# Up products of a ConvFFN in unsplit fp32, with 32-column weight blocks stationary in four column quarters of the array

### What does this kernel compute?

```python
h2 = rmsnorm(x, norm_pre_ffn[l])
up = causal_dwconv(h2 @ w_up[l].astype(h2.dtype), conv_f_w[l], conv_f_b[l])   # 1024 -> 5632, 3 taps
u_gate, u_val = jnp.split(up, 2, axis=-1)
y = jax.nn.gelu(u_gate, approximate=True) * u_val
x = x + rmsnorm(y @ w_down[l].astype(y.dtype), norm_post_ffn[l])              # 2816 -> 1024
```

### What was edited?

The up weights are no longer split. A block of 128 x 32 raw weights becomes the stationary operand, in the column quarter of the array that belongs to its 32 output channels, and the 66 token columns of an unsplit `g_f` move; the product comes out with channels on partitions. The turns of the up output go. Since the norm's scale now lies along the free axis, it is spread over the partitions once by a product of ones with a diagonal, and VectorE multiplies it in as it takes the group from its bank. The taps read that copy. A raw buffer of an up tile is free once TensorE has used it.

```diff
+UP_COLS = 32
...
-        g_hi = ffn("g_hi", [P, KD, M], F32R)
-        g_lo = ffn("g_lo", [P, KD, M], F32R)
+        g_f = ffn("g_f", [P, KD, M])
         yf = ffn("yf", [P, KF, OWN])
-        u_tm = [ffn(f"u_tm{s}", [P, HALF]) for s in range(2)]
+        u_s = [ffn(f"u_s{s}", [P, 4, M]) for s in range(2)]
+        ones = ffn("ones", [P, P])
+        rs_diag = ffn("rs_diag", [P, M])
+        rs_bc = ffn("rs_bc", [P, M])
...
-                if m >= TILE["down0"]:
+                if m >= TILE["up0a"]:
...
-            split_hi(TILE["up0a"])
             rms_halves(M, lambda b: bank[b][0:M, :], lambda b: (tile_done, TILE[f"out{b}b"] + 1), 0,
                        out_squared, out_half, out_ln, out_rs)
-            split_hi(TILE["up0b"])
             for b in range(2):
                 act.wait_ge(h2_turned, b + 1)
-                blocks4(bank[2 + b][:, 0:KT * M], g_hi, b).then_inc(h2_hi_ready, 1)
-            for n in range(TILE["up1a"], TILE["up2b"]):
-                split_hi(n)
+                blocks4(bank[2 + b][:, 0:KT * M], g_f, b).then_inc(h2_ready, 1)
             rms_halves(M, lambda b: x1[0:M, HALF * b:HALF * b + HALF], lambda b: (x1_ready, b + 1), 2,
                        x1_squared, x1_half, x1_ln, x1_rs)
+            act.wait_ge(rs_spread, 1)
+            A(rs_bc[:, :], bank[2][:, 0:M], ACT.Copy).then_inc(rs_bc_ready, 1)
...
-                act.wait_ge(up_turned, g + 1)
+                act.wait_ge(up_read, g + 1)
                 if g >= 2:
                     act.wait_ge(y_made, g - 1)
                 for v in range(2):
                     c = O_FFN + FPB * (4 * g + v)
-                    A(u_c[g % 2][:, v, :], bank[6 + g % 2][:, M * v + HALO:M * v + M], ACT.Identity,
+                    A(u_c[g % 2][:, v, :], u_s[g % 2][:, v, HALO:M], ACT.Identity,
                       bias=col(pv, c + FFN_TAPS), scale=col(pv, c + FFN_TAPS - 1)).then_inc(gate_tap2, 1)
 
-
-            act.wait_ge(x1_rs, 1)
+            nc.scalar.preload_act_table(ACT.Gelu_apprx_tanh)
             for g in range(N_UPG):
-                n = TILE[f"up{g}a"]
-                if 0 < g < N_UPG - 2:
-                    split_hi(n + 4)
-                if g == 1:
-                    nc.scalar.preload_act_table(ACT.Gelu_apprx_tanh)
-
-                act.wait_ge(tile_done, TILE[f"up{g}b"] + 1)
-                if g >= 2:
-                    act.wait_ge(up_turned, g - 1)
-                A(u_tm[g % 2][0:M, :], bank[4 + g % 2][0:M, :], ACT.Copy, scale=rs_c[0:M, 2:3]).then_inc(up_read, 1)
+                first_tap(g)
                 if g:
-                    first_tap(g - 1)
-                if g < N_UPG - 2:
-                    split_hi(n + 5)
-                if g >= 2:
-                    gelu(g - 2)
-            first_tap(N_UPG - 1)
-            gelu(N_UPG - 2)
+                    gelu(g - 1)
...
-            split_lo(TILE["up0a"])
...
-                dve.wait_ge(h2_hi_ready, b + 1)
-                low4(four(bank[2 + b][:, 0:KT * M]), g_hi, g_lo, b).then_inc(h2_ready, 1)
-            split_lo(TILE["up0b"])
-            split_lo(TILE["up1a"])
...
+            dve.wait_ge(x1_rs, 1)
+            V.tensor_scalar(rs_diag[0:M, :], ident[0:M, 0:M], rs_c[0:M, 2:3], None, ALU.mult).then_inc(rs_diag_made, 1)
+
+            def up_out(g):
+
+                dve.wait_ge(tile_done, TILE[f"up{g}b"] + 1)
+                if g == 0:
+                    dve.wait_ge(rs_bc_ready, 1)
+                if g >= 2:
+                    dve.wait_ge(tap0, 4 * g - 4)
+                    dve.wait_ge(gate_tap2, 2 * g - 2)
+                V.tensor_tensor(u_s[g % 2][:, :, :], bank[4 + g % 2][:, 0:KT * M].rearrange("p (a b) -> p a b", b=M),
+                                rs_bc[:, :].unsqueeze(1).to_broadcast([P, KT, M]), ALU.mult).then_inc(up_read, 1)
+
             def taps(g):
 
-                dve.wait_ge(gate_tap2, 2 * g + 2)
-                uc = u_c[g % 2]
+                uc, us = u_c[g % 2], u_s[g % 2]
+                dve.wait_ge(up_read, g + 1)
                 for v in (2, 3):
                     c = O_FFN + FPB * (4 * g + v)
-                    V.tensor_scalar(uc[:, v, :], bank[6 + g % 2][:, M * v + HALO:M * v + M], col(pv, c + FFN_TAPS - 1),
+                    V.tensor_scalar(uc[:, v, :], us[:, v, HALO:M], col(pv, c + FFN_TAPS - 1),
                                     col(pv, c + FFN_TAPS), ALU.mult, ALU.add).then_inc(value_tap2, 1)
                 for t, after in ((1, tap1), (0, tap0)):
-                    for v in range(4):
-                        src = bank[6 + g % 2][:, M * v:M * v + M]
+                    for v in (2, 3, 0, 1):
                         if t == 0:
-                            dve.wait_ge(tap1, 4 * g + v + 1)
+                            dve.wait_ge(tap1, 4 * g + (2, 3, 0, 1).index(v) + 1)
                         elif v >= 2:
                             dve.wait_ge(value_tap2, 2 * g + v - 1)
-                        V.scalar_tensor_tensor(out=uc[:, v, :], in0=src[:, t:t + OWN],
+                        else:
+                            dve.wait_ge(gate_tap2, 2 * g + v + 1)
+                        V.scalar_tensor_tensor(out=uc[:, v, :], in0=us[:, v, t:t + OWN],
                                                scalar=col(pv, O_FFN + FPB * (4 * g + v) + t), in1=uc[:, v, :],
                                                op0=ALU.mult, op1=ALU.add).then_inc(after, 1)
 
@@ -1245,19 +1242,11 @@
                 dve.wait_ge(tap0, 4 * g + 4)
                 V.tensor_tensor(yf[:, 2 * g:2 * g + 2, :], uc[:, 0:2, :], uc[:, 2:4, :], ALU.mult).then_inc(y_made, 1)
 
-            split_lo(TILE["up1b"])
             for g in range(N_UPG):
-                n = TILE[f"up{g}a"]
-                if g < N_UPG - 2:
-                    split_lo(n + 4)
+                up_out(g)
+                taps(g)
                 if g:
-                    taps(g - 1)
-                if g < N_UPG - 2:
-                    split_lo(n + 5)
-                if g >= 2:
-                    gated(g - 2)
-            taps(N_UPG - 1)
-            gated(N_UPG - 2)
+                    gated(g - 1)
...
-            def up_turn(g):
-                pe.wait_ge(up_read, g + 1)
-                if g >= 2:
-                    pe.wait_ge(tap0, 4 * g - 4)
-                else:
-
-                    pe.wait_ge((r_ready, i_ready)[g], HEADS)
-                turn4(bank[6 + g % 2], u_tm[g % 2], 0).then_inc(up_turned, 1)
+            def up_tile(psum, n, x, k0, first, last):
+
+                slot = RAW_SLOT[n]
+                pe.wait_ge(w_landed[slot], 16 * RAW_SLOT[:n + 1].count(slot))
+                for k in range(KT):
+                    for v in range(KT):
+                        for q in range(0, P, UP_COLS):
+                            c = HALF * k + P * v + q
+                            ins = MM(psum[q:q + UP_COLS, M * v:M * v + M], w_raw[slot][:, c:c + UP_COLS], x[:, k0 + k, :],
+                                     start=first and k == 0 and v == 0,
+                                     stop=last and k == KT - 1 and v == KT - 1)
+                return ins.then_inc(tile_done, 1)
 
             pe.wait_ge(mix_ready, 2)
             for g in range(N_UPG):
-                psum = bank[4 + g % 2][0:M, :]
                 if g >= 2:
                     pe.wait_ge(up_read, g - 1)
                 for b in range(2):
                     if g == 0:
                         pe.wait_ge(h2_ready, b + 1)
-                    half_tile(psum, TILE[f"up{g}" + "ab"[b]], block_of(g_hi), block_of(g_lo), KT * b, b == 0, b == 1)
-                if g:
-                    up_turn(g - 1)
-
-
-
+                    up_tile(bank[4 + g % 2], TILE[f"up{g}" + "ab"[b]], g_f, KT * b, b == 0, b == 1)
+                if g == 0:
+                    pe.wait_ge(rs_diag_made, 1)
+                    pe.wait_ge(ones_made, 1)
+                    MM(bank[2][:, 0:M], ones[0:M, :], rs_diag[0:M, :], start=True, stop=True).then_inc(rs_spread, 1)
 
             def down(g):
 
@@ -1586,8 +1577,6 @@
             pe.wait_ge(out_gained, 2)
             for g in range(N_UPG):
                 down(g)
-                if g == 1:
-                    up_turn(N_UPG - 1)
             pe.wait_ge(fold_made, 2)
             pe.wait_ge(d_squared, 1)
             MM(bank[2][:, 0:1], fold[:, :], col(ssq, 0), start=True, stop=True).then_inc(d_summed, 1)
```

More of the change, by code:

```diff
@@ L365, in layer @@
         h2_turned = sem("h2_turned")
-        h2_hi_ready = sem("h2_hi_ready")
+        ones_made = sem("ones_made")
+        rs_spread = sem("rs_spread")
+        rs_diag_made = sem("rs_diag_made")
+        rs_bc_ready = sem("rs_bc_ready")
         h2_ready = sem("h2_ready")
         up_read = sem("up_read")
-        up_turned = sem("up_turned")
         gate_tap2 = sem("gate_tap2")
@@ L537, in _ @@
             i_times_x(HEADS - 1)
+            pool.wait_ge(tile_done, TILE[f"P{HEADS - 1}"] + 1)
+            G.memset(ones[:, :], 1.0).then_inc(ones_made, 1)
         @block.scalar
@@ L1207, in _ @@
```

(5 more changed lines are left out.)

### Where does the old version spend its time?

How to read it: one execution, slowest core, us unless ns; L and a number is a source line. 1 busy time by engine, 2 the same in 40 slices (tenths; PEclk the granted TensorE clock), 3 DMA queues, 4 the chain that set the end, 5 groups by cost and what they waited for, 6 DMA issues and landing times.

```text
span 386.4 us, 4769 instructions; the slowest of 8 cores (380.6 to 386.4 us)
## 1 busy us (share of the span) xinstructions
PE 365.6 (95%) x1706; PEld 250.9 (65%) x1706; DVE 305.6 (79%) x447; ACT 245.2 (63%) x318; POOL 45.2 (12%) x78
## 2 busy tenths in 40 slices
PE   7999999999999999999999989977999999989994
PEld 4988686867778888768668667633665655545331
DVE  0665987769897805898888988999999999999721
ACT  3465653778775508778777949764567897867311
POOL 1010002040505000501404103110000000000000
PEclk9999999999999999999999999996999999999998
DMA  7993385423536110539259566868499999998961
GB/s 214 322 361 123 123 298 180 165 122 109 219 109 220 60 48 19 215 109 345 91 217 329 173 198 255 327 204 346 142 322 345 349 365 348 354 330 301 303 262 27
DMA packets 13382, 86.46 MB, mean 224 GB/s; under 512 B 1496, under 2 KB 2152, under 8 KB 3375
## 3 DMA queue, kind: packets, MB, share of 16 engines
q1 hardware_dynamic: 12649, 85.63, 63.2%
q10 hardware_dynamic: 710, 0.53, 0.5%
HBM read 85.36 MB, written 0.26 MB: 222 GB/s over the span
## 4 chain that ended last, share of the span: by engine, by line
DVE 48%; PE 37%; issue 7%; ACT 7%; ACTq 1%; POOL 0%; DVEq 0%; POOLq 0%
DVE w_lo L881 24%; PE bank L1318 6%; PE bank L1578 5%; PE bank L1313 5%; PE bank L1314 5%; DVE xc L1016 3%; DVE u_c L1237 3%; ACT w_hi L553 3%; PE bank L1388 3%; PE bank L1392 3%; PE bank L1389 3%; PE bank L1296 3%; DVE l L1040 2%; DVE f_t L996 1%; DVE pq L996 1%
## 5 line engine op out<-in xcount | busy, mean ns | idle before, releaser
L881 DVE TENSOR_TENSOR w_lo<-w_raw,w_hi 128x2048 fp32r<-128x2048 f32 x66 | 149.1, 2282 | 12.6 <-ACT w_hi L553 12.5
L553 ACT ACTIVATE w_hi<-w_raw 128x2048 fp32r<-128x2048 f32 x63 | 118.8, 1908 | 1.3 <-PE bank L1318 1.2
L1313 PE MATMUL bank<-w_hi,h_hi 128*66 128x512 f32 (+1 forms) x144 | 57.8, 401 | 0.0
L1314 PE MATMUL bank<-w_hi,h_lo 128*66 128x512 f32 (+1 forms) x144 | 56.6, 393 | 0.0
L1388 PE MATMUL bank<-h_hi,w_hi 128*128 128x512 f32 x128 | 51.4, 401 | 0.0
L1389 PE MATMUL bank<-h_lo,w_hi 128*128 128x512 f32 x128 | 50.4, 394 | 0.0
L1318 PE MATMUL bank<-w_lo,h_hi 128*66 128x512 f32 (+1 forms) x144 | 39.4, 395 | 1.8 <-DVE w_lo L881 1.8
L1313 PE MATMUL bank<-w_hi,g_hi 128*66 128x512 f32 x88 | 34.8, 396 | 0.3 <-issue 0.3
L1314 PE MATMUL bank<-w_hi,g_lo 128*66 128x512 f32 x88 | 34.6, 393 | 0.0
L1392 PE MATMUL bank<-h_hi,w_lo 128*128 128x512 f32 x128 | 32.4, 395 | 0.0
L1318 PEld LDWEIGHTS bank<-w_lo,h_hi 128*66 128x66 f32 (+1 forms) x144 | 22.6, 159 | 13.4 <-DVE w_lo L881 3.8
(11 more groups left out here) (190 smaller groups left out, 552.7 us busy)
## 6 DMA issues: line engine op xcount, KB each, us to landing
w_raw<-weights_dram SPq DMA_DIRECT2D x77, 1024.0 KB, 7.1
x_in<-x_dram SPq DMA_DIRECT2D x4, 512.0 KB, 11.3
lru_w<-lru_w_dram SPq DMA_DIRECT2D x1, 1024.0 KB, 19.5
v_own<-v_tm ACTq DMA_DIRECT2D x2, 132.0 KB
x<-x_dram SPq DMA_DIRECT2D x1, 264.0 KB
g_post<-gains_dram SPq DMA_DIRECT2D x1, 264.0 KB
g_pref<-gains_dram SPq DMA_DIRECT2D x1, 264.0 KB
valid<-there_dram SPq DMA_DIRECT2D x1, 256.0 KB, 19.5
```

The lines of the kernel that those rows point to most:

```text
L553: A(w_hi[PART_SLOT[n]][:, :], w_raw[RAW_SLOT[n]][:, :], ACT.Copy).then_inc(hi_ready, 1)
L881: V.tensor_tensor(w_lo[PART_SLOT[n]][:, :], w_raw[RAW_SLOT[n]][:, :], w_hi[PART_SLOT[n]][:, :].bitcast(F32), ALU.subtract).then_inc(lo_rea ...
L1313: MM(psum, xh, part_of(w_hi, n, k), start=first, stop=False)
L1314: return MM(psum, xl, part_of(w_hi, n, k), start=False, stop=False)
```

### How long did it take before?

| | |
|---|---|
| time, median of 3 (lowest to highest) | 387.35 us (387.04 to 388.29) |
| the profiled execution's own time | 388.14 us |
| its span, slowest core (all: 380.6 to 386.4) | 386.4 us |
| busy TensorE / its weight loads / VectorE / ScalarE | 365.6 / 250.9 / 305.6 / 245.2 us |
| read from HBM | 85.36 MB, 222 GB/s over the span |
| granted TensorE clock, mean | 0.986 |

### What was expected?

The prediction took TensorE's array time alone to bound the up stage: 22 tiles of 3.85 us, 84.7 us against 69.2, add 15.5 us; less 1.4 us for the earlier start and last turn gives 401 us, range 389 to 428.

### What happened to the run time?

Run time went up by 11.6%.

| | before | after |
|---|---|---|
| time, median (lowest to highest) | 387.40 us (387.04 to 388.29), 4 runs | 433.01 us (431.29 to 433.45), 4 runs |
| ratio | | 1.116, 95% interval 1.114 to 1.118 |
| span of the slowest core in the profile | 386.4 us | 431.1 us |
| span, all cores | 380.6 to 386.4 us | 422.8 to 431.1 us |

The page of the changed kernel: busy time, granted clock and transfers in 40 slices, the instruction queue, and the largest group of the up products (columns: busy us, mean ns of one | idle before it).

A forecast was written before the change was run, and what follows sets the result against it.

The forecast's parts named there:

- the prediction's sum: Up stage: 22 tiles at 3.85 us, 84.7 us against 69.2, adds 15.5 us; less 1.4 us it is 14 us.
- VectorE's subtraction sets the pace before: Up stage before: VectorE's 2.2 us subtraction per tile plus the taps mainly set the pace, 3.15 us a tile.
- lets the stage start 1 us earlier: Ahead of the norm: removing the split of one up tile starts the stage 1 us earlier.
- TensorE sets the pace: New up stage: VectorE, left with about 3 us of work per group, drops off the path; TensorE takes 3.85 us a tile.
- Four quarters run only two passes deep: New up products: passes start in order, never more than two at once, so 128 passes need 64 slots, 3.85 us.
- a pair of passes shares a slot of 0.060 us: New up products: two passes of 66 columns start together, 0.055 us by share of 0.43 us, taken as 0.060 us.
- the quarters overlap fully: New up products: if all four quarters overlap, a tile costs TensorE about 1.9 us; faster had chance 0.13.
- the rival: Up stage with full overlap: transfers set 3.0 us a tile, 66 us for 22 tiles, near 382.8 us; faster 0.13.
- The short instructions might not be issued fast enough: New up products: if a slot's four short instructions can't be issued in its 60 ns, it is slower still; no size.

### Why the prediction missed the size

The main cause of the 45.6 us is the supply of TensorE's instructions, a term that the prediction's sum didn't have: it priced an up tile by the array's time alone, 3.85 us, where the array needed 2.05 us and the instructions took about 5.3 us to arrive (116.1 us over 22 tiles). The new up products have 128 passes a tile, each a weight load and a matmul: 256 instructions, one 16 KB fetch. TensorE executes them in 2.05 us at full clock, and the next 256 arrive later, so that it stood idle for 52.4 of the stage's 116.1 us. The evidence is of three kinds. In time: each of the 20 stalls ends 1.31 to 1.57 us after an instruction packet has ended. By dose: with half of the calls left out there were 10 stalls and the kernel took 386.7 us; with 64-column blocks, which need half of the instructions for the whole product, again 10 stalls and 392.9 us; with twice the instructions 42 stalls and 536.0 us. By exclusion: with an eighth of the weight bytes the stalls remain, so they are no wait for weights.

The run with an eighth of the bytes also splits the cost. There the stage took 79.4 us (290.84 to 370.21), 33.6 of them idle: that is the price of fetches beside nearly idle DMA engines, and already 10 us more than the 69.2 us of before. The other 36.7 us (116.1 less 79.4) went away with the bytes: the wait from TensorE's resumption to the start of the next fetch is 2.7 us in the mean in the changed kernel (from 309 us on), and 1.2 us with few bytes.

The trace doesn't show the low clock as a second cost beside this one. It lengthened the busy time, to 63.7 us (116.1 less 52.4) in place of the 45.1 us (22 times 2.05) of full clock, but busy time is not the stage's time. From 309.00 us on, ten bursts ran at the low clock, in 3.1 to 3.7 us each, and every one of them still ended 0.06 to 3.0 us before the next instructions came. From one resumption to the next these rounds took 4.5 us in the mean, and the eight that ran at full clock 6.0 us. In such a round a faster clock would have turned busy time into idle time, unless it also brought the fetch forward, which no run tested by itself. With few bytes the clock stayed at 1.00; that the longer stalls lower it is the likely reading, not one tested by itself either.

Point by point:

- *VectorE's subtraction sets the pace before, 3.15 us a tile; the change takes it away and lets the stage start 1 us earlier, and TensorE sets the pace.* Right in the main: VectorE was busy 5.5 us in 20 in the new stage, and waited for TensorE; the start came 2.7 us earlier. But what TensorE's pace hung on was not its array.
- *Four quarters run only two passes deep, because the starts are in order; a pair of passes shares a slot of 0.060 us, and 64 slots make 3.85 us a tile.* This step failed. 128 passes took 2.05 us, 16 ns each: at 0.055 us of streaming for a pass that is all four at once and little more (0.055 / 4 = 0.014 us). The pairs seen in the down products were two because there are two column halves, and I took that for a limit. The Trainium skill, "TensorEngine Tiling (Array Packing)", Key Properties, says that different tiles can execute loads and matmuls in parallel; the 16 ns agree.
- *If the quarters overlap fully, the transfers set the pace and the time is near 382.8 us.* The condition came true and the time did not: the rival lacked the same term as the forecast. Where the instructions were halved with the array time and the transfers left whole, the kernel took 386.7 us with the DMA engines full, and its stage 67.7 us (288.67 to 356.34) where the rival had 66, so the bound by transfers was about right.
- *The short instructions might not be issued fast enough.* It was named in one clause, as a matter of 15 ns each, with no size. Issue in a burst was no limit: 128 loads and 128 matmuls passed in 2.05 us, 8 ns each. The missing term was the supply per 256 instructions, and the page before had its signs: 13 instruction packets of 16 KB, and a count of instructions per tile that the diff raised from 24 to 256.
- *Slower, 401 us, 389 to 428.* The direction was right, for a reason that was not. The forecast of +14 us came from a slot price that was nearly twice too high; the measured +45.6 us from waits for instructions that were not in the sum. With 2.05 us a tile the same sum would have ended at the rival's 382.8 us, a little under the time before, so the right sign was luck.

On the fetches, the Trainium skill, "Runtime: NRT & Kernel Launch", Instruction fetch mechanics, says that an engine's instructions are refilled in blocks of 16 KiB, 256 instructions, by a DMA queue of its own while the current ones execute, and that crossing a block is mostly hidden. The traces agree on the block and the queue. They agree on "hidden" only where a block lasts: with 8.4 us of work per 256 instructions there were 22 fetches and no stall; in the changed kernel, with 2.05 to 3.7 us of work, 20 of 22 fetches showed as a stall.

### What carries over to other kernels?

Count instructions beside array time. On TensorE here 256 instructions (128 load and matmul pairs) needed about 3.7 us beside nearly idle DMA engines, and about 5.3 us beside the weight transfers; work cut into pieces that finish faster than that gains nothing from a finer cut. The width that keeps the array's time short with fewer instructions is worth the search: for 66 moving columns a tile took 128 passes of 16 ns with 32-column blocks (2.05 us), 64 of 36 ns with 64 (2.3 us, at a granted 0.81) or 32 of 112 ns with 128 (3.6 us). A removed bottleneck is a reason to price the next one by its own unit, and the instruction queue's packet count is on the page.

### What did the runs show of the hardware?

- A pass with a 128-column fp32 block stationary and 66 columns moving took 112 ns from start to start, as much as one that moves 128 (18 in 2.17 us before, which is 112 ns from start to start and the tail of the last one). So the wide blocks are bound by something other than the moving columns. A turn, which loads 128 columns over 66 rows and moves 66, took only about 62 ns, so it is not the number of loaded columns alone; what it is was not separated.
- A fully busy TensorE can stay at 1.2 GHz: with 128-column blocks the slow core of the profiled run kept a granted 0.50 from 290.5 to 440.7 us, in which it never paused. One or two cores in each run took as long, at a mean of 0.83, and the others had 0.98 to 0.99, on the same program. With the padding of one-column products behind these blocks all eight did. What decides it was not found.
- From the end of an instruction packet to the first pass took 1.24 to 1.60 us in all kernels with stalls, whatever else the DMA engines did, and the packet itself 0.9 to 1.9 us; what varied most was the time until the packet started, from 1.0 to 5.4 us after the last resumption.
- Little is held in advance: ahead of the changed kernel's up stage the last instruction packet had ended at 273.60 us, and TensorE stalled for the first time at 291.30 us, after 150 passes of the stage, 300 instructions.
